# Attention scores from three passes over rounded parts and rests of Q and K, in place of one fp32 product

**Profile.** How to read it: one execution, slowest core, us unless ns; L and a number is a source line. 1 busy time by engine, 2 the same in 40 slices (tenths; PEclk the granted TensorE clock), 3 DMA queues, 4 the chain that set the end, 5 groups by cost and what they waited for, 6 DMA issues and landing times.

```text
span 936.7 us, 12697 instructions
## 1 busy us (share of the span) xinstructions
PE 924.4 (99%) x4845; PEld 777.8 (83%) x4845; DVE 600.4 (64%) x875; ACT 422.3 (45%) x673; POOL 276.1 (29%) x239
## 2 busy tenths in 40 slices
PE   8999999999999999999999999999999999999997
PEld 5788888888888888787776677889999999888886
DVE  6956776545454964687775577787777877533334
ACT  6753223332322132483576646655556555322124
POOL 0021111111113522155863655832111110035124
PEclk9999999999999999999999999999999999999999
DMA  9936556556553663314411112286777775623302
GB/s 356 379 117 211 189 192 199 193 180 206 192 175 129 200 240 116 102 68 135 118 63 46 45 54 82 70 255 158 183 190 180 179 193 147 225 79 107 124 18 90
DMA packets 50507, 144.88 MB, mean 155 GB/s; under 512 B 5264, under 2 KB 7440, under 8 KB 50448
## 3 DMA queue, kind: packets, MB, share of 16 engines
q1 hardware_dynamic: 45008, 134.65, 42.3%
q0 software_dynamic: 4896, 8.92, 6.0%
q10 hardware_dynamic: 544, 0.52, 0.2%
HBM read 138.83 MB, written 4.19 MB: 153 GB/s over the span
## 4 chain that ended last, share of the span: by engine, by line
PE 94%; DVE 2%; DMA 2%; ACT 1%; issue 1%; SPq 1%; ACTq 0%; DVEq 0%
PE bank L890 23%; PE bank L892 23%; PE bank L891 23%; PE bank L1001 6%; PE bank L1003 6%; PE bank L1002 6%; PE bank L1307 2%; PE bank L1331 1%; DMA ada_first<-ada_w 1%; PE bank L1318 1%; DMA raw_d<-wunits 1%; PE bank L975 1%; PE bank L1071 1%; PE bank L976 1%; PE bank L969 1%
## 5 line engine op out<-in xcount | busy, mean ns | idle before, releaser
L1434 DVE TENSOR_TENSOR w_lo<-raw,w_hi 128x1024 fp32r<-128x1024 f32 (+1 forms) x117 | 160.7, 1383 | 132.2 <-ACT w_hi L1406 131.8
L890 PE MATMUL bank<-h_hi,w_hi 128*128 128x512 f32 x455 | 178.7, 393 | 0.0
L892 PE MATMUL bank<-h_hi,w_lo 128*128 128x512 f32 x455 | 177.2, 389 | 0.0
L891 PE MATMUL bank<-h_lo,w_hi 128*128 128x512 f32 x455 | 177.2, 389 | 0.0
L1406 ACT ACTIVATE w_hi<-raw 128x1024 fp32r<-128x1024 f32 (+1 forms) x118 | 118.7, 1023 | 117.5 <-PE bank L892 111.5
L890 PE MATMUL bank<-a_hi,w_hi 128*128 128x512 f32 (+1 forms) x338 | 128.0, 379 | 0.0
L891 PE MATMUL bank<-a_lo,w_hi 128*128 128x512 f32 (+1 forms) x338 | 127.7, 378 | 0.0
L892 PE MATMUL bank<-a_hi,w_lo 128*128 128x512 f32 (+1 forms) x338 | 127.7, 378 | 0.0
L2542 POOL TENSOR_TENSOR a_lo<-act_t,a_hi 128x512 fp32r<-128x512 f32 x27 | 37.8, 1398 | 251.2 <-ACT a_hi L1529 251.1
L892 PEld LDWEIGHTS bank<-h_hi,w_lo 128*128 128x128 f32 x455 | 85.4, 188 | 18.1
L890 PEld LDWEIGHTS bank<-h_hi,w_hi 128*128 128x128 f32 x455 | 85.4, 188 | 17.9 <-issue 0.5
(11 more groups left out here) (374 smaller groups left out, 1948.6 us busy)
## 6 DMA issues: line engine op xcount, KB each, us to landing
raw<-wunits SPq DMA_DIRECT2D x110, 512.0 KB, 3.3
ada_ring<-ada_w SPq DMA_DIRECT2D x56, 512.0 KB, 4.3
raw_ab<-wunits SPq DMA_DIRECT2D x18, 512.0 KB, 4.7
ada_first<-ada_w SPq DMA_DIRECT2D x16, 512.0 KB, 11.1
raw<-wunits SPq DMA_DIRECT2D x32, 256.0 KB, 3.7
raw<-wunits POOLq DMA_DIRECT2D x32, 256.0 KB, 4.8
raw<-wunits SPq DMA_DIRECT2D x16, 384.0 KB, 2.9
raw_d<-wunits SPq DMA_DIRECT2D x17, 256.0 KB, 2.8
```

The lines of the kernel that those rows point to most:

```text
L890: mm(out, lh, rh, start=first, stop=False)
L891: mm(out, lh, rl, start=False, stop=False)
L892: return mm(out, ll, rh, start=False, stop=last)
L1434: nc.vector.tensor_tensor(lo, raw_of(n, width), hi.bitcast(F32), SUB).then_inc(s_lo, 1)
```

**Old kernel.**

| what | value |
|---|---|
| median time | 938.01 us |
| profiled execution: time, span | 938.53 us, 936.7 us |
| TensorE matmul busy | 924.4 us (99%) |
| VectorE, ScalarE, GpSimd busy | 600.4 us (64%), 422.3 us (45%), 276.1 us (29%) |
| score matmuls (line 1307) | 64 records, 471.5 to 534.9 us |
| stretch 470 to 480 us: TensorE, VectorE, ScalarE, GpSimd busy | 10.00, 7.71, 6.59, 7.33 us |
| stretch 480 to 490 us: the same | 9.83, 7.52, 9.53, 5.87 us |
| stretch 490 to 500 us: the same | 10.00, 4.96, 7.38, 2.50 us |
| granted TensorE clock in these stretches | 1.00 |

**Task.**

```python
def attend_block(i):                       # i: block of 128 queries
    s = (jnp.einsum('bqhd,bkhd->bhqk', qn, k_nope)
         + jnp.einsum('bqhr,bkr->bhqk', qr, k_rope)).astype(jnp.float32) * sm_scale
    mask = key_chunk[None, :] <= q_chunk[:, None]
    s = jnp.where(mask[None, None], s, -jnp.inf)
    p = jax.nn.softmax(s, axis=-1).astype(v.dtype)
    return jnp.einsum('bhqk,bkhd->bqhd', p, v)
```

**Change tried.** K and Q of each head get a rounded part and a rest, and the scores are made by `mm3`. ScalarE writes the 16 rounded parts, 512 columns each. The rests of Q and of K of heads 0 to 3 are made by VectorE, those of K of heads 4 to 7 by GpSimd inside the loop. The parts of K and of Q of heads 0 and 1 (but for the four rests of GpSimd) stand ahead of the step loop in each engine's order, those of Q of heads 2 to 7 in the loop, one step after the copy that completes Q. Semaphores with a use earlier in the kernel are used again.

```diff
+K_LOW_AFTER = {2: 4, 8: 5, 10: 6, 12: 7}
+        with ExitStack() as scores_ctx:
+            K_hi = sb("K_hi", [P, HEADS, TOK], F32R, scores_ctx)
...
+        Q_lo = sb("Q_lo", [P, QRING, TOK], F32R, scores_ctx)
+        K_lo = sb("K_lo", [P, HEADS, TOK], F32R, scores_ctx)
...
+        Q_hi = lat[:, 2 * KQ:2 * KQ + QRING, :]
...
                 if i == 0:
-                    q_ready(pe, hd)
+                    pe.wait_ge(s_ql, QL_0 + hd + 1)
+                    pe.wait_ge(*((s_kl, KL_0 + hd + 1) if hd < K_DVE else (s_klp, KLP_0 + hd - K_DVE + 1)))
                 if k >= 2:
                     pe.wait_ge(s_exp, k - 1)
-                mm(bank[S_BANK[k % 2]][:, 0:(i + 1) * P], Q[:, hd % QRING, i * P:(i + 1) * P],
-                   K[:, hd, 0:(i + 1) * P], start=True, stop=True).then_inc(s_s, 1)
+                rows, keys = slice(i * P, (i + 1) * P), slice(0, (i + 1) * P)
+                mm3(bank[S_BANK[k % 2]][:, keys], (Q_hi[:, hd % QRING, rows], Q_lo[:, hd % QRING, rows]),
+                    (K_hi[:, hd, keys], K_lo[:, hd, keys]), True, True).then_inc(s_s, 1)
...
+            def k_high(hd):                                   # ScalarE
+
+                if hd == 0:
+                    act.wait_ge(s_kall, 32)
+                    act.wait_ge(s_mst, 2)
+                    act.wait_ge(s_full, KKV + KQ)
+                    emptied(act, T_V - 1)
+                fn(K_hi[:, hd, :], K[:, hd, :], ACT.Copy).then_inc(s_kh, 1)
+
+            def q_high(hd):
+
+                act.wait_ge(*((s_evd, sum(EVD[:T_Q + hd + 1])) if hd < 2 else (s_qr, hd - 1)))
+                act.wait_ge(*((s_eva, sum(EVA[:T_Q + hd + 1])) if hd < 2 else (s_qn, hd - 1)))
+                fn(Q_hi[:, hd % QRING, :], Q[:, hd % QRING, :], ACT.Copy).then_inc(s_qh, 1)
+
             for j in range(QB):
                 ...                                           # copy of V, block j
+                k_high(j)
...
             for hd in range(2):
                 ...
                 fn(Q[0:NOPE, hd, :], bank[mix_bank(t)][0:NOPE, :], ACT.Copy).then_inc(s_eva, 1)
+                q_high(hd)
+                if hd == 0:
+                    k_high(4)
+                    k_high(5)
             act_hi(act, S_UQ0 + LEAD)
+            k_high(6)
+            k_high(7)
             for step in range(STEPS + 5):
...
+                if step - 2 in FILL_STEP[1::2]:
+                    gi = FILL_STEP[1::2].index(step - 2)
+                    if FILL[gi][0] == "q":
+                        q_high(int(FILL[gi][1]))
...
+            def k_low(hd):                                    # VectorE
+
+                dve.wait_ge(s_kh, KH_0 + hd + 1)
+                tt(K_lo[:, hd, :], K[:, hd, :], K_hi[:, hd, :].bitcast(F32), SUB).then_inc(s_kl, 1)
+
+            def q_low(hd):
+
+                dve.wait_ge(s_qh, QH_0 + hd + 1)
+                tt(Q_lo[:, hd % QRING, :], Q[:, hd % QRING, :], Q_hi[:, hd % QRING, :].bitcast(F32), SUB).then_inc(s_ql, 1)
+
             lo_after(U_KNOPE)
+            k_low(0)
+            k_low(1)
             lo_after(U_V)
...
                 q_rope(Q[:, hd, :], bank[mix_bank(t)]).then_inc(s_evd, 1)
+                q_low(hd)
+            k_low(2)
+            k_low(3)
             dve_lo_half(dve, S_UQ0 + LEAD, 0)
             for step in range(STEPS + 5):
...
+                if step - 2 in FILL_STEP[1::2]:
+                    gi = FILL_STEP[1::2].index(step - 2)
+                    if FILL[gi][0] == "q":
+                        q_low(int(FILL[gi][1]))
...
+                if step in K_LOW_AFTER:                       # GpSimd
+                    hd = K_LOW_AFTER[step]
+                    pool.wait_ge(s_kh, KH_0 + hd + 1)
+                    tt(K_lo[:, hd, :], K[:, hd, :], K_hi[:, hd, :].bitcast(F32), SUB).then_inc(s_klp, 1)
```

More of the change, by code:

```diff
@@ L421, in build @@
         proj_ctx.close()
+        scores_ctx = ExitStack()
+        Q_lo = sb("Q_lo", [P, QRING, TOK], F32R, scores_ctx)
+        K_lo = sb("K_lo", [P, HEADS, TOK], F32R, scores_ctx)
+        scores_ctx.close()
         Q = sb("Q", [P, QRING, TOK], F32, mix_ctx)
@@ L557, in build @@
         TOKEN_BANK = [(6, 7, 0, 1), (2, 3, 4, 5)]
-        s_cols, s_pos = sem("cols_loaded"), sem("pos_loaded")
+        s_cols, s_pos = sem("cols_loaded"), sem("pos_loaded_q_lo")
         s_c, s_poolw = sem("c_loaded"), sem("poolw_loaded")
@@ L567, in build @@
         s_cact = sem("c_act_ready_root_guess")
-        s_xk, s_full0 = sem("x_kept_block_sums"), sem("first_full_columns")
+        s_xk, s_full0 = sem("x_kept_block_sums"), sem("first_full_columns_k_lo")
         s_ones = sem("ones_and_pad_ready")
@@ L573, in build @@
         s_out = sem("out_stored")
-        s_bn, s_tv = sem("x_stats"), sem("x_root")
+        s_bn, s_tv = sem("x_stats_q_hi"), sem("x_root_k_hi")
         s_xna = sem("x_normal")
@@ L577, in build @@
         s_tp, s_tfree = sem("x_transposed_block_products"), sem("x_copied")
-        s_fc, s_bp = sem("first_columns_blocks_rounded"), sem("bias_pairs")
+        s_fc, s_bp = sem("first_columns_blocks_rounded"), sem("bias_pairs_k_lo_pool")
         s_e = [None] + [sem(f"e_done{p}") for p in range(1, 4)]
@@ L641, in build @@
         s_gs, s_copy = s_xna, s_tfree
+        Q_hi = lat[:, 2 * KQ:2 * KQ + QRING, :]
+        s_kh, s_kl, s_klp, s_qh, s_ql = s_tv, s_full0, s_bp, s_bn, s_pos
+        KH_0, KL_0, KLP_0, QH_0, QL_0 = ROOT_STEPS, 2, 2, (BN_PARTS + 1) * QB, 16
+        K_DVE = HEADS // 2
         s_acc1 = [sem(f"first_sum_added{i}") for i in range(2)]
@@ L705, in fill_emptied @@
                 eng.wait_ge(s_pr, n + 1)
[L707 to L713, removed]
         def res_done(p):
```

**Effect.** The kernel now needs 1.7% more time.

The changed kernel took 954.53 us (median of 5) against 937.66 us (median of 5): a ratio of 1.017, 95% interval 1.0152 to 1.0188. Measured once more beside the first three experiments it took 952.9 us (median of 4) against 937.68 us, 1.0163 (1.0148 to 1.0178). It is slower, by some 15 us. The first of the five executions took 3274.3 us, with matmuls of 512 columns of 1.10 us instead of 0.39, for a reason that is not known, and is left out of the ratio.

A forecast was written before the change was run, and what follows sets the result against it. TensorE was taken to bound the attention. Some 3 us won by shorter scores against 3.3 lost to stalls meant no change: 938.6 us, 8 times in 10 between 935.8 and 942.0.

The forecast's parts named there:

- the scores get shorter: Attention scores on TensorE: three passes save 0.17 us over 512 keys, less over fewer, some 3 us in all.
- the first four parts of K fit into ScalarE's gaps between the copies of V: Ahead of the loop: ScalarE makes these rounded parts, 0.63 us each, in its gaps between copies of V.
- the head of the loop stalls for 2.7 us: Before step 0: added parts and rests delay its exponential to about 477.4 us, stalling TensorE near 2.7 us, never regained.
- ScalarE's fullness: Loop, 480 to 490 us: ScalarE, busy 9.53 of 10 us, gets two more parts of Q, perhaps 0.6 us lost.
- The strongest way to slower: Loop: dearer narrow scores, ScalarE stalling several steps by half a microsecond, about 941.5 us; slower by over 0.2% had 0.33.

The follow-up runs named there:

- the first three experiments: Changed kernel run again: 952.9 us; changed kernel with scores as one fp32 product: 952.3 us; kernel before with three-pass scores on ready parts: 936.51 us.

**Why the prediction was wrong.**

The prediction was no change, 938.6 us with a range up to 942.0; the kernel takes 952.9 to 954.5. The main cause is that TensorE, which had set the pace, now waits for the rounded parts and rests of Q and K and for exponentials that come late behind them, 11.9 us of idle time in the attention against 0.45: with the parts made and waited for, but the scores as one fp32 product, the kernel took 952.3 us, all of the loss; with three-pass scores on parts that stood ready, it took 936.51 us, 1.2 us less than before (937.68).

- That the scores get shorter was right; its size was too large. 3 us were expected, 1.2 (0.4 to 2.1) came with the passes alone. For wide scores the sizes held (0.69 us instead of 0.86 over 512 keys, 0.36 instead of 0.43 over 256). Over 128 keys the product was read as 0.42 us, with other instructions in it; it was 0.22 us in the timeline of before (486.75 to the next start at 486.97), and the three passes take 0.28. By starts the saving is 8 x (0.17 + 0.12 + 0.07 - 0.06) = 2.4 us, of which 0.7 were waited away with the passes alone.
- That the first four parts of K fit into ScalarE's gaps between the copies of V was wrong. It looked at the room in ScalarE's time, not at what the first part waits for: the rotary rows of K come by a DMA that needs 9.3 us to land, and ScalarE stood 4.5 us at that point with the copies of V, a weight rounding and the pooling tiles behind it. The kernel before shows the DMA too: 9.1 us to landing, which leaves K complete only when the last copy of V has begun. The first score came at 475.6 instead of 471.5 us. With those parts behind the copies, the rounding and the table load, and two rests moved along, the kernel took 948.68 us.
- That the head of the loop stalls for 2.7 us which nothing gives back was right in kind and too small: the exponential of step 0 was expected near 477.4 us and came at 479.9. With the first four parts of K moved it came at 477.6, so 2.3 of the missing 2.5 us are that wait and what stood behind it. With the rests of Q inside the loop moved as well, the score of step 2 began some 3 us later than before (478.08, 474.97): the term held once its premise did.
- That ScalarE's fullness, 9.53 of 10 us, costs 0.6 us in the loop was wrong. The price was not in the busy time but in the order: VectorE made each rest of Q ahead of the next maximum and waited for ScalarE's last piece of the same step, 11.5 us in six places. The next exponential came late by it, and two steps on TensorE's scores, by 1.62 us in the place looked at. With the rest of Q behind the next maximum and nothing else changed, the kernel took 947.63 us. ScalarE's busy time from 480 to 490 us fell, to 8.30 of 10 us.
- The clock did not occur in the prediction. Behind two of the gaps TensorE ran at 1.2 GHz, in stretches of about 4 and 3 us, which made its matmuls 3.3 us longer. Of the first stretch hardly more than 0.3 us was lost, as TensorE would otherwise have waited for the exponential of step 0; of the second nothing shows, as the chain of waits runs through VectorE and ScalarE there and TensorE waited right behind it. With both orders changed (those parts of K and the rests of Q later) the clock was 1.00 in every stretch of the attention and the kernel took 945.99 us.
- The strongest way to slower, as it was named, was narrow scores that cost more and a full ScalarE, 941.5 us. The narrow scores were dearer by 0.06 us each, 0.5 us in all; the wait for a DMA and the maximum held up behind another engine's last piece were not in it.

Of the 15.2 us (952.9 - 937.7), then, 6.9 are shown to hang on the order of the added work. The other 8.3 are waits, too (7.6 us of idle TensorE from 470 to 560 us), about 3 of them the stall at the head of the loop that was forecast at 2.7; how they could be had back was not tried.

**What to carry to other kernels.**

Before a piece of work is put into a gap of an in-order engine, look up what the piece itself waits for (here a DMA of 9 us) and what stands behind it; a gap has room only for work that is ready. In a loop in which two engines hand each other pieces, put what is needed later behind what the next step needs now, or each engine gives its delay to the other. A saving of a few tenths of a microsecond per product on the pacing engine is soon lost once that engine has to wait for its operands. Its clock may fall behind such a gap as well; that costs time only where the engine would not have had to wait anyway.

**What the runs showed of the hardware that was not expected.**

The clock fell not only behind the gap of 4.42 us, but also at 490 us, where TensorE's longest single wait in the 6 us before was 1.62 us and it had been busy for 4.38 of them. It did not fall behind every such wait: from 500 to 510 us, with one of 1.69 us and 8.31 of 10 us busy, it stayed at 1.00. The Trainium skill, page "TensorE: Matmul & The Clock Gate", section "Part 1: The HAM clock gate", says that the throttled state is the default and that activity releases it; the trace agrees, matmuls of 512 columns started 0.42 us apart behind both waits (from 476.61 and 490.86 us) and 0.23 to 0.24 us apart again from 480.02 and 493.42 us on.

A rest of K took VectorE 1.48 us in one place and 0.65 in another (two each, 2.96 and 1.29 us), from the same operands in SBUF:

```profile
464.90 2.96 DVE L2461 TENSOR_TENSOR K_lo<-K,K_hi 128x512 fp32r<-128x512 f32 x2 [3.46 <-ACT K_hi L1819]
...
477.53 1.29 DVE L2461 TENSOR_TENSOR K_lo<-K,K_hi 128x512 fp32r<-128x512 f32 x2
```

In the first place GpSimd was busy (9.36 of the 10 us from 460 to 470), with additions of tiles in SBUF from 464.77 to 470.13 us but for a short break, in the second idle (0.00 of the 4 us from 476 to 480). The Trainium skill, page "SBUF — State Buffer", section "Who interferes with whom", says that a VectorE instruction with two inputs in SBUF contends with a GpSimd instruction that reads SBUF; the trace agrees.
